# The causal depthwise convolution of a ConvFFN: one tap formed by ScalarE, two by VectorE straight from PSUM

**Trace summary.** How to read it: one execution, slowest core, us unless ns; L and a number is a source line. 1 busy time by engine, 2 the same in 40 slices (tenths; PEclk the granted TensorE clock), 3 DMA queues, 4 the chain that set the end, 5 groups by cost and what they waited for, 6 DMA issues and landing times.

```text
span 2968.4 us, 65866 instructions; the slowest of 8 cores (2958.0 to 2968.4 us)
## 1 busy us (share of the span) xinstructions
PE 2407.2 (81%) x21326; PEld 1138.3 (38%) x21326; DVE 1945.9 (66%) x3449; ACT 1778.6 (60%) x2347; POOL 533.0 (18%) x650
## 2 busy tenths in 40 slices
PE   3788888873787789889887988898898879888867
PEld 1344444432443344334433433343344334333323
DVE  3666666651357854994698379738955993687684
ACT  3455555520566667677776767777677777675221
POOL 1000000000212222232232223222222322231010
PEclk8899999985589999999999989999999999999998
DMA  9877776628324331532343234315332532342220
GB/s 265 207 215 216 205 218 211 185 77 286 123 84 133 97 100 51 176 106 88 93 150 97 80 115 141 104 56 167 104 103 78 156 108 76 108 140 86 72 85 29
DMA packets 233835, 384.90 MB, mean 130 GB/s; under 512 B 18704, under 2 KB 181008, under 8 KB 230304
## 3 DMA queue, kind: packets, MB, share of 16 engines
q1 hardware_dynamic: 233216, 380.10, 41.5%
q10 hardware_dynamic: 288, 0.59, 0.1%
HBM read 319.15 MB, written 61.47 MB: 128 GB/s over the span
## 4 chain that ended last, share of the span: by engine, by line
PE 39%; DVE 30%; issue 15%; ACT 9%; SPq 3%; DMA 3%; DVEq 2%; ACTq 0%; POOL 0%; PEldq 0%; POOLq 0%
PE PS L1521 9%; DVE Y L1136 7%; DVE Y L1132 7%; PE PS L1408 6%; PE PS L1428 5%; PE PS L1511 5%; ACT PT L800 4%; PE PS L1469 4%; PE PS L1257 4%; DVE Y L1086 3%; PE PS L1252 2%; DVE VP L1033 2%; ACT AG L776 1%; DVE ACTT L1089 1%; DMA XA<-x 1%
## 5 line engine op out<-in xcount | busy, mean ns | idle before, releaser
L800 ACT ACTIVATE PT<-PS 128x1024 bf16<-128x1024 f32 (+3 forms) x1152 | 1082.0, 993 | 312.0 <-PE PS L1408 255.2
L1511 PE MATMUL PS<-HT,WR 128*128 128x512 bf16 x2816 | 770.3, 394 | 163.3 <-ACT AG L776 125.1
L1196 POOL TENSOR_TENSOR VP<-VR,WG 128x520 bf16<-128x520 bf16 x288 | 374.5, 1300 | 1257.6 <-ACT WG L713 681.5
L1428 PEld LDWEIGHTS PS<-VP,PT 128*128 128x128 bf16 x8832 | 393.6, 100 | 361.1 <-issue 245.2
L1428 PE MATMUL PS<-VP,PT 128*128 128x65 bf16 x8832 | 476.6, 198 | 8.9 <-DVE OB L1051 8.9
L1408 PE MATMUL PS<-QR,KR 64*128 64x512 bf16 (+2 forms) x2304 | 368.4, 388 | 116.5 <-ACT PT L800 109.5
L776 ACT COPY AG<-PS 128x512 f32<-128x512 f32 x352 | 207.2, 595 | 346.7 <-DVE Y L1086 323.5
L1511 PEld LDWEIGHTS PS<-HT,WR 128*128 128x128 bf16 x2816 | 235.2, 100 | 395.5 <-issue 252.2
L1521 PE MATMUL PS<-WD,ACTT 128*128 128x512 bf16 x1408 | 351.4, 380 | 3.5 <-DVE ACTT L1089 3.5
L1214 POOL COPY AG<-AHALO 128x2 f32<-128x2 f32 x352 | 155.8, 457 | 1058.8 <-DVE Y L1086 762.4
L1132 DVE TENSOR_SCALAR Y<-AG,WC,BC 128x512 f32<-128x512 f32 x352 | 279.0, 793 | 74.3 <-ACT AG L776 65.3
(11 more groups left out here) (160 smaller groups left out, 1874.4 us busy)
## 6 DMA issues: line engine op xcount, KB each, us to landing
WR<-wusc SPq DMA_DIRECT2D x176, 512.0 KB, 3.9
VR<-vsc SPq DMA_DIRECT2D x288, 130.0 KB, 3.0
KR<-ksc SPq DMA_DIRECT2D x288, 128.0 KB, 2.9
XA<-x SPq DMA_DIRECT2D x15, 2048.0 KB, 13.4
WST<-w_up SPq DMA_DIRECT2D x44, 512.0 KB, 8.6
WR<-wosc SPq DMA_DIRECT2D x16, 1024.0 KB, 4.9
X<-x SPq DMA_DIRECT2D x8, 2048.0 KB, 10.2
out<-X SPq DMA_DIRECT2D x32, 512.0 KB, 5.1
```

What stands on the lines that cost most here:

```text
L800: a.activation(out=PT[s % NPT][:, :, d * 128:512], in_=sc[:, :, d * 128:512], func=AF.Exp).then_inc(s_exp, 1)
L1196: p.tensor_tensor(out=VP[1][n % NPR][:, :].rearrange("p (b c) -> p b c", b=8), in0=VR[n % NVR][:, :].rearrange("p (b c) -> p b c", b=8), i ...
L1428: r = pe.matmul(PSUM[:, o:o + 65], lhsT=PT[s % NPT][:, e, q * 128:(q + 1) * 128], rhs=VP[q // 2][n % NPR][:, (kb % 4) * VW + 65 * e:(kb % ...
L1511: r = pe.matmul(b, lhsT=WR[:, q % 4, k * 256 + y * 128:k * 256 + (y + 1) * 128], rhs=HT[:, k, :], start=(k == 0), stop=(k == 7))
```

**Timings so far.**

| what | value |
|---|---|
| time, median of 2 runs | 2993.58 us (2971.77 to 3015.39) |
| the profiled execution | 2969.9 us |
| its span (slowest core) | 2968.4 us |
| TensorE busy | 2407.2 us, 81% |
| VectorE busy | 1945.9 us, 66% |
| ScalarE busy | 1778.6 us, 60% |
| GpSimd busy | 533.0 us, 18% |
| ScalarE copy of UP chunks (L776) | 207.2 us, 595 ns each, 352 |
| VectorE tap 2 (L1132), tap 1 (L1136), tap 0 (L1139) | 279.0, 275.7, 269.1 us |
| VectorE gate products (L1089) | 121.8 us |

**Task.**

```python
def conv_ffn(h, w_up, w_conv, b_conv, w_down):
    a = h @ w_up                                   # 1024 -> 5632
    a = causal_depthwise_conv(a, w_conv, width=3) + b_conv
    g, val = split(a, 2)                           # 2816 each
    return (silu(g) * val) @ w_down
# x = x + concat(gMLP heads, forgetting attention) @ w_out
# x = x + conv_ffn(RMSNorm(x)); out = RMSNorm(x)
```

**Patch.** ScalarE no longer copies an UP chunk: it writes w2 a[t] + b from PSUM into the tile Y. VectorE adds w1 a[t-1] and w0 a[t-2], reading PSUM at an offset of one and two columns, and the last of the two frees the bank. The product with the tanh (`gate_silu`) and the product with the value half (`gate_value`) now stand between the two taps of a chunk. The halo's share of the first two columns is worked out by GpSimd once for a channel block, and added by it to Y after tap 0. The tanh is written to a tile of its own (the former mask), where it was written to AG.

```diff
@@ ScalarE
                     if j >= 2:
-                        if y == 0:
-                            a.wait_ge(s_gt, j - 1)
-                        else:
-                            a.wait_ge(s_c0, u - 3)
...
-                    a.copy(out=AG[u % 4][:, 2:514], in_=bank(b)).then_inc(e, 1)
+                        a.wait_ge(s_actt, j - 1)
+                    a.activation(out=Y[u % 4][:, :], in_=bank(b), func=AF.Identity, bias=BC[:, cj:cj + 1],
+                                 scale=WC[:, cj, 2:3]).then_inc(s_c2, 1)
                     if y == 1 and x:
                         tanh(j - 1)
...
             def tanh(j):
                 u = 2 * j
-                a.wait_ge(s_c0, u + 1)
-                a.activation(out=AG[u % 4][:, 0:512], in_=Y[u % 4][:, :], func=AF.Tanh, scale=0.5).then_inc(s_th, 1)
+                a.wait_ge(s_hal, u + 1)
+                if j:
+                    a.wait_ge(s_gt, j)
+                a.activation(out=TH, in_=Y[u % 4][:, :], func=AF.Tanh, scale=0.5).then_inc(s_th, 1)
@@ VectorE
+            def gate_silu(j):
                 u = 2 * j
                 v.wait_ge(s_th, j + 1)
-                v.wait_ge(s_c0, u + 2)
-                v.scalar_tensor_tensor(out=Y[u % 4][:, :], in0=AG[u % 4][:, 0:512], scalar=1.0, in1=Y[u % 4][:, :],
+                v.wait_ge(s_hal, u + 1)
+                v.scalar_tensor_tensor(out=Y[u % 4][:, :], in0=TH, scalar=1.0, in1=Y[u % 4][:, :],
                                        op0=ALU.add, op1=ALU.mult).then_inc(s_gt, 1)
+
+            def gate_value(j):
+                u = 2 * j
                 v.wait_ge(s_gt, j + 1)
+                v.wait_ge(s_hal, u + 2)
                 v.tensor_tensor(out=ACTT[:, j % 22, :], in0=Y[u % 4][:, :], in1=Y[(u + 1) % 4][:, :], op=ALU.mult).then_inc(s_actt, 1)
...
+            def tap1(c, u, cj):
+                v.wait_ge(s_c2, u + 1)
+                v.scalar_tensor_tensor(out=Y[u % 4][:, 1:512], in0=bank(6 + c % 2)[:, 0:511], scalar=WC[:, cj, 1:2], in1=Y[u % 4][:, 1:512],
+                                       op0=ALU.mult, op1=ALU.add).then_inc(s_c1, 1)
+
+            def tap0(c, u, cj):
+                v.wait_ge(s_c1, u + 1)
+                v.scalar_tensor_tensor(out=Y[u % 4][:, 2:512], in0=bank(6 + c % 2)[:, 0:510], scalar=WC[:, cj, 0:1], in1=Y[u % 4][:, 2:512],
+                                       op0=ALU.mult, op1=ALU.add).then_inc(s_le[c % 2], 1)
...
-                    v.tensor_scalar(out=Y[u % 4][:, :], in0=AG[u % 4][:, 2:514], scalar1=WC[:, cj, 2:3], scalar2=BC[:, cj:cj + 1],
-                                    op0=ALU.mult, op1=ALU.add).then_inc(s_c2, 1)
...
                     if i and x < 4 and y == 0:
                         final(i - 1, x)
+                    u, j, cj = 44 * i + 2 * x + y, 22 * i + x, y * NCH + x
+                    tap1(c, u, cj)
+                    if x and y == 0:
+                        gate_silu(j - 1)
+                    elif x:
+                        gate_value(j - 1)
+                    tap0(c, u, cj)
@@ GpSimd
-                p.tensor_copy(out=AG[u % 4][:, 0:2], in_=AHALO[:, x, y, 2 * i:2 * i + 2]).then_inc(s_hal, 1)
...
+                p.wait_ge(s_le[c % 2], c // 2 + 1)
+                p.tensor_tensor(out=Y[u % 4][:, 0:2], in0=Y[u % 4][:, 0:2], in1=HCON[:, x, y, 2 * i:2 * i + 2], op=ALU.add).then_inc(s_hal, 1)
```

More of the change, by code:

```diff
@@ L280, in build_nc @@
         WG = [T("WG%d" % i, [128, 2, NB, 2], F32) for i in range(2)]
-        AG = [T("AG%d" % i, [128, SEG + 2], F32) for i in range(4)]
+        HCON = T("HCON", [128, NCH, 2, NT], F32)
+        HTMP = T("HTMP", [128, 2, 2, NS], F32)
+        SCR = [T("SCR%d" % i, [128, SEG], F32) for i in range(3)]
         Y = [T("Y%d" % i, [128, SEG], F32) for i in range(4)]
         HB = [Y[i][:, :].bitcast(BF16) for i in range(4)]
-        DMP = AG[0][:, 0:512].bitcast(BF16)
-        HBH = AG[1][:, 0:512].bitcast(BF16)
+        TH = MASKH[:, :].bitcast(F32)
+        DMP = SCR[0][:, :].bitcast(BF16)
+        HBH = SCR[1][:, :].bitcast(BF16)
         XH = X[1][0:NT, 3, :]
@@ L332, in build_nc @@
         s_ah1, s_ahalo = S("halo_a"), S("halo_ready")
-        s_ag, s_hal = S("ag_ready"), S("halo_in")
-        s_c2, s_c1, s_c0 = S("tap2"), S("tap1"), S("tap0")
+        s_hc, s_hcon, s_hal = S("halo_step"), S("halo_part"), S("halo_added")
+        s_c2, s_c1 = S("tap2"), S("tap1")
         s_th, s_gt, s_actt = S("tanh_ready"), S("gate"), S("actt_ready")
@@ L753, in linear @@
                         a.wait_ge(e, c // 2 + 1)
-                        a.activation(out=AG[2][0:NT, 0:512].bitcast(BF16), in_=XH, func=AF.Square, accum_out=ST[0:NT, 40:41]).then_inc(s_sqh, 1)
+                        a.activation(out=SCR[2][0:NT, :].bitcast(BF16), in_=XH, func=AF.Square, accum_out=ST[0:NT, 40:41]).then_inc(s_sqh, 1)
                 elif kind == "T":
@@ L765, in linear @@
                     j = 22 * i + x
+                    cj = y * NCH + x
                     a.wait_ge(s_lf, c + 1)
                     if j >= 2:
-                        if y == 0:
-                            a.wait_ge(s_gt, j - 1)
-                        else:
-                            a.wait_ge(s_c0, u - 3)
[L772 to L775, removed]
-                    a.copy(out=AG[u % 4][:, 2:514], in_=bank(b)).then_inc(e, 1)
+                        a.wait_ge(s_actt, j - 1)
+                    a.activation(out=Y[u % 4][:, :], in_=bank(b), func=AF.Identity, bias=BC[:, cj:cj + 1],
+                                 scale=WC[:, cj, 2:3]).then_inc(s_c2, 1)
                     if y == 1 and x:
@@ L1080, in add_x, with gate @@
                 v.tensor_tensor(out=x, in0=x, in1=bank(6 + c % 2)[0:x.shape[0], :], op=ALU.add).then_inc(s_le[c % 2], 1)
-            def gate(j):
+            def gate_silu(j):
                 u = 2 * j
                 v.wait_ge(s_th, j + 1)
-                v.wait_ge(s_c0, u + 2)
-                v.scalar_tensor_tensor(out=Y[u % 4][:, :], in0=AG[u % 4][:, 0:512], scalar=1.0, in1=Y[u % 4][:, :],
+                v.wait_ge(s_hal, u + 1)
+                v.scalar_tensor_tensor(out=Y[u % 4][:, :], in0=TH, scalar=1.0, in1=Y[u % 4][:, :],
                                        op0=ALU.add, op1=ALU.mult).then_inc(s_gt, 1)
+            def gate_value(j):
+                u = 2 * j
                 v.wait_ge(s_gt, j + 1)
+                v.wait_ge(s_hal, u + 2)
                 v.tensor_tensor(out=ACTT[:, j % 22, :], in0=Y[u % 4][:, :], in1=Y[(u + 1) % 4][:, :], op=ALU.mult).then_inc(s_actt, 1)
+            def gate(j):
+                gate_silu(j)
+                gate_value(j)
+            def tap1(c, u, cj):
[6 more added lines that the diff above has]
+                                       op0=ALU.mult, op1=ALU.add).then_inc(s_le[c % 2], 1)
             def linear(c):
@@ L1204, in halo @@
                 u = 44 * i + 2 * x + y
-                if i == 0:
+                if i == 0 and y == 0:
                     p.wait_ge(s_ahalo, x + 1)
[L1207 to L1213, removed]
-                p.tensor_copy(out=AG[u % 4][:, 0:2], in_=AHALO[:, x, y, 2 * i:2 * i + 2]).then_inc(s_hal, 1)
+                    ah = AHALO[:, x, :, :].rearrange("p a (i t) -> p a i t", t=2)
+                    hc = HCON[:, x, :, :].rearrange("p a (i t) -> p a i t", t=2)
+                    w = [WC[:, :, z].rearrange("p (a c) -> p a c", a=2)[:, :, x].unsqueeze(2).to_broadcast([128, 2, NS]) for z in range(2)]
+                    if x:
+                        p.wait_ge(s_hcon, x)
+                    p.tensor_tensor(out=HTMP[:, 0, :, :], in0=ah[:, :, :, 0], in1=w[0], op=ALU.mult).then_inc(s_hc, 1)
+                    p.tensor_tensor(out=HTMP[:, 1, :, :], in0=ah[:, :, :, 1], in1=w[1], op=ALU.mult).then_inc(s_hc, 1)
+                    p.tensor_tensor(out=hc[:, :, :, 1], in0=ah[:, :, :, 1], in1=w[0], op=ALU.mult).then_inc(s_hc, 1)
+                    p.wait_ge(s_hc, 3 * x + 3)
+                    p.tensor_tensor(out=hc[:, :, :, 0], in0=HTMP[:, 0, :, :], in1=HTMP[:, 1, :, :], op=ALU.add).then_inc(s_hcon, 1)
+                    p.wait_ge(s_hcon, x + 1)
+                p.wait_ge(s_le[c % 2], c // 2 + 1)
+                p.tensor_tensor(out=Y[u % 4][:, 0:2], in0=Y[u % 4][:, 0:2], in1=HCON[:, x, y, 2 * i:2 * i + 2], op=ALU.add).then_inc(s_hal, 1)
             lin = 0
```

**After the run.** New time over old: 1.2254, so slower.

The change makes the kernel slower: the ratio of the new time to the old is 1.2254, with a 95% interval of 1.2240 to 1.2269. The profiled core spans 3639.7 us, 671.3 us more than before; the granted clock averages 0.84, where it was 0.92.

A forecast was written before the change was run, and what follows sets the result against it. VectorE was taken to bound the up-projection stretches before; after, TensorE's 5.9 us plus 2.6 us idle make 8.5 us a pair against 7.08. Over 154 pairs beside attention that is +220 us: 3200 us, range 3080 to 3320.

The forecast's parts named there:

- the ring: Pairs beside attention: gate half's bank waits for value half's fill, tap 2, tanh, product, tap 0; TensorE idle about 2.6 us.
- VectorE was the limit in these stretches: Up-projection stretches: VectorE works through a 7.08 us pair without a gap; the change removes 1.28 + 0.54 us per pair.
- the chain from the end of the value half to the free bank: Tap 2 0.61, tanh 0.66, product 0.68, tap 0 0.75: 2.7 us, near 3 with semaphores, plus up to 1 behind an exponential.
- can cover only about 1 us with attention matmuls: TensorE, waiting for the gate half's bank, fills about 1 us with attention matmuls ahead in its order; idle about 2.6 us.
- TensorE's own work: Per up-projection pair TensorE needs about 5.9 us, from 24.87 of 30 us busy in the kernel before.
- The pair of 7.08 us: One gate and value pair of the kernel before, 1856.32 to 1863.40, taken as the base for the 154 pairs beside attention.
- the last 22 pairs: Pairs without attention: about 3.5 us of matmuls plus the same 3 us, near what they take now; no change.
- The other way out that the prediction named: Chain hidden by TensorE's remaining attention work and early banks: 154 pairs save 1.0 us each, time 2820 us; faster: chance 0.10.

**Why the prediction missed.**

The prediction said slower, by the right ring, at 3200 us (3080 to 3320); it took 3638 to 3644 us. The direction and the ring held, and the size was off by a factor near three (+670 us measured, +220 to +230 forecast), because the prediction counted nothing for the clock and too little idle time.

The main cause, stated outright: the gate half's PSUM bank is given back by VectorE's tap 0 (the last of its two taps), and that tap stands behind a SiLU product whose tanh ScalarE issues only after TensorE has filled the value half. TensorE waited 560 us for tap 0 before up-projections, and it came out of these waits at a lower clock. Issuing the tanh one half earlier, and nothing else, took the time from about 3640 back to 2964 to 2976 us, the time of the kernel before (ratio 1.0002).

Step by step. A pair is the gate half and the value half of one channel block, 16 matmuls of the up-projection with the attention work woven in. The means are over 20 pairs of each of segments 1 to 6, which run beside attention and have no halo chunks between their pairs.

- Held: VectorE was the limit in these stretches before, and the change relieves it. It was busy 91% of segments 1 to 6 before, and its busy time in the whole kernel fell from 1945.9 to 1674.5 us. The four taps from PSUM cost 0.74 us each, as much as the ones from SBUF (0.75).
- Held: the chain from the end of the value half to the free bank, forecast as 3 us plus up to 1 us behind an exponential. It measured 3.85 us in one pair beside attention (2113.74 to 2117.59 in the trace of the kernel after), of which 0.76 us passed before ScalarE took up the identity; that identity was counted at 0.61 us, the time of the copy, and took 0.78.
- Failed: of this chain TensorE "can cover only about 1 us with attention matmuls", which left 2.6 us of idle time a pair. In that pair it covered nothing: behind the last matmul of the value half came the matmul that waits for the bank, and TensorE ran nothing of what stood behind it. The mean idle time was 3.8 us a pair, 1.2 us more than forecast.
- Failed, and the larger term: TensorE's own work was taken at the clock of the kernel before, 5.9 us a pair. Nearly the same matmuls kept it busy 8.00 us a pair, where the mean of the kernel before was 6.15: about 1.8 us more, with the granted clock at 0.78 to 0.81 in these segments, where it had been 0.95 to 0.98. With the stall filled by matmuls whose results nobody reads and the ring unchanged, the clock was 0.96 to 0.99 there, TensorE's other work took 6.17 us a pair, and the kernel 3453 us where it took 3638.
- Together: forecast were 8.5 us a pair against 7.08, a loss of 1.4 us. Measured were 11.8 us against 7.66, a loss of 4.1: 1.8 us by the clock and 2.3 us of added idle time (1.5 to 3.8). The pair of 7.08 us that was read before the change was lighter than the mean, which raised both sides and is no part of the miss.
- Failed, small: "the last 22 pairs", which run without attention, were to see no change. They went from 6.09 to 7.62 us, +31 us over 20 pairs. Without attention the ring is bare: 3.70 us of matmuls, then 3.23 us idle, 6.93 us, and more in pairs whose matmuls take longer (5.30 us in the next). Timeline of the kernel after:

```profile
3507.48 3.70 PE L1525 MATMUL PS<-HT,WR 128*128 128x512 bf16 x16 [3.23 <-DVE Y L1106]
...
3511.33 0.78 ACT L773 ACTIVATE Y<-PS,BC,WC 128x512 f32<-128x512 f32 x1 [1.03 <-PE PS L1525]
3512.01 0.62 ACT L790 ACTIVATE MASKH<-Y 128x512 f32<-128x512 f32 x1
3512.80 0.69 DVE L1086 SCALAR_TENSOR_TENSOR Y<-MASKH,Y 128x512 f32<-128x512 f32 x1 [1.65 <-ACT MASKH L790]
3513.41 0.74 DVE L1106 SCALAR_TENSOR_TENSOR Y<-PS,WC,Y 128x510 f32<-128x510 f32 x1
3514.41 5.30 PE L1525 MATMUL PS<-HT,WR 128*128 128x512 bf16 x16 [3.23 <-DVE Y L1106]
```

- Overlooked: segment 0, which was counted with the others. A third chunk a pair, the halo's, shares the two banks there, and the segment lost 5.4 us a pair (9.12 to 14.50), 108 us over 20 pairs. TensorE waited for tap 0 twice a pair: 74.3 us in all before the halo's chunk and 34.0 us before the gate half.
- The other way out that the prediction named (2820 us, if the chain were hidden) didn't come even where the tanh's wait was taken away. With the tanh early, TensorE still waits 196 us for tap 0: a bank is held through ScalarE's identity and two taps with a product between. In segments 1 to 6 a pair gains 0.4 to 0.55 us, not 1.0, and segment 0 takes it back (+56 us). With both products behind the taps TensorE still waited 227 us, and the kernel took 2984 to 2991 us. No arrangement that was run made the new division of work faster than the old one, and what would have to change in segment 0 stays open.

On the clock: behind the stall ahead of that pair (4.06 us up to 2106.44), the rows show matmuls of 128 x 512 at nearly twice their time (1.85 us for four, later 1.02) with a granted clock of 0.52, which is the lower of the two levels, 1.2 GHz against 2.4. The Trainium skill, "TensorE: Matmul & The Clock Gate", section "What's actually happening", says: "the default state is throttled, and activity releases the throttle." The trace agrees: the level fell after idle time (0.78 to 0.81 in segments 1 to 6) and stayed up when most of the idle time was filled with matmuls whose results nobody reads (0.96 to 0.99).

**What to carry to other kernels.**

When a PSUM bank's release moves to another engine, walk that engine's order from the release backward and ask of each instruction ahead of it what it waits for; if the answer leads to the engine that wants the bank, or to one that waits for it, the path is a ring, and what the waiting engine has nothing to put into is added to every turn, however idle the engines look. Here such a stall cost more than its length, since TensorE came out of it at the lower clock: 3.8 us of idle time a pair, 2.3 more than before, carried another 1.8 us of slower matmuls. And before giving up the division of work, look for the one instruction that is issued late: here it was the tanh, though moving it only brought back the old time.

**What the runs showed of the hardware.**

- ScalarE's identity with a scale and a bias from SBUF takes 0.780 us for 128 x 512 from PSUM (772 to 783 ns over 352), its copy of the same tile 0.593 us (586 to 614): the tap in place of the copy costs 0.19 us.
- VectorE's taps with one operand in PSUM kept their time beside GpSimd: 731 to 752 ns over 704 of them in the kernel after. The same operation with both tensors in SBUF took up to 1611 ns (tap 1) and 1640 ns (tap 0) in the kernel before, and the value product, both inputs in SBUF, up to 1392 ns against a median of 682 in the kernel after. One of the long taps before (1.35 us from 929.58) and two long value products after (1.39 us from 2106.76 and from 2117.91) each ran beside GpSimd's product of VR and WG. The Trainium skill, "SBUF — State Buffer", section "Who interferes with whom", says that a VectorE instruction with two SBUF inputs contends with a GpSimd instruction that reads SBUF, and one with at most one SBUF input, outside the two-port modes, does not. The trace agrees in both halves: none of the 704 taps with an operand in PSUM took over 752 ns.
- Extra matmuls made a kernel faster: 3216 more of them, placed in TensorE's stalls, took 185 us off (3638 to 3453 us).
